# Two transformer blocks in one kernel: weight parts around the norms in another order, function tables fetched early, and five groups of narrow leading products

## The chip, the cores and the metric

The kernel runs on one core of a Trainium2 chip. The metric is the device time of one execution in microseconds (us); lower is better. The engines named below are PE (TensorE, the matrix products, with its weight loads shown apart as PEld), DVE (VectorE), ACT (ScalarE), POOL (GpSimd) and SP (SyncE, which issues most DMAs). Each runs its own list of instructions in order and waits on semaphores for the others.

## The reference, cut to what matters

Two blocks of two layers each run one after the other on 256 tokens of width 1024. The change touches only the second block, where a stream x and a context stream ctx go through a mixer and a convolutional feed-forward network:

```python
def second_block(x, c, ctx, ...):
    for layer in range(2):
        last = layer == 1
        h, h_c = modulate(x, ...), modulate(ctx, ...)      # RMS norm, gain, shift
        if layer % 2 == 0:
            y, y_c = even_mixer(h, ...), even_mixer(h_c, ...)
        else:
            q, k, v = qkv_heads(h, ...); q_c, k_c, v_c = qkv_heads(h_c, ...)
            y = _merge(neighbourhood_attention(q, k, v, k_c, v_c, rpb)) @ odd_w_o[i]
        x = x + g1 * y
        x = x + g2 * conv_ffn(modulate(x, ...), w_up, conv_w, conv_b, w_down)
        if not last:
            ctx = ctx + cg1 * y_c
            ctx = ctx + cg2 * conv_ffn(modulate(ctx, ...), ...)
    return x

def conv_ffn(h, w_up, conv_w, conv_b, w_down):
    a = h @ w_up                                # gate and value, 2816 wide each
    g = (three taps of gate along the tokens) + conv_b
    return (silu(g) * val) @ w_down
```

## The kernel before

**Products.** Each fp32 product is made of three products in the 4-byte format fp32r: a weight tile is split into a high part `w_hi` (ACT, a copy, line 1650, function `high`) and a low part `w_lo` (DVE, a subtraction, line 2299, function `low`), and so are the activations (`h_hi` and `h_lo`, `f_hi` and `f_lo`). Per 128 rows of the contraction PE then does three matmuls of 128 weight columns on 256 moving columns: `w_lo` with high, `w_hi` with low, `w_hi` with high. A unit is one weight tile of 128 x 2048 numbers, that is eight chunks `c` of 256 columns; 24 matmuls give one output of 128 x 256. SP loads the raw tile of unit u when PE is through with unit u - 4 (four slots); `high` and `low` of unit u + 2 stand in the lists of ACT and DVE at unit u, unless the list says "ahead".

**Order.** `end_order()` writes the second block out by hand as the list `END`, and each engine walks this list and issues its own share of every entry. A "unit" does the products of one tile; a "part" does the products of one tile for one stream `s` (0 is x, 1 is ctx). The kinds used here are `eo` (the output weights of the even mixer, four tiles), `up0` and `down0` (feed-forward of the first layer, both streams), `nq`, `nk`, `nv` (query of x alone, key and value of both streams in the second layer), `wo`, `up1` and `down1` (the second layer, x alone). PE's results go to three PSUM banks, `banks_g`, in turn; `bank_empty(k)` waits until the job three before has been read out.

**The norms.** Each norm has a tag ("01" after the even mixer, "10" after the first feed-forward, "11" after `wo`) and a stream. Its steps are, in the order of the chain:

- "part" or "unit" ends on PE; DVE adds the gated result to the stream (lines 2354 and 2446);
- "squares" (ACT, line 1775) and "sums" (DVE, line 2468) for each of the eight chunks;
- "norm sum": PE sums over the width (line 1057, four matmuls of one column), ACT takes the root (line 1782), DVE the reciprocal (line 2474);
- "norm spread": PE spreads the result over the partitions (line 1065), ACT copies it (line 1789);
- "chunk" 0 to 7: POOL or DVE multiplies (lines 1961, 2332), ACT and DVE make the high and the low part (lines 1798, 1801, 1805, 2486, 2489). The products behind the norm wait for these chunk by chunk.

Two of the norms' sums stand inside the products of another tile (`SUMS_INSIDE`), and for "01" of stream 1 `up_first` places them: unit `up0` 0 is done for stream 0 first (two jobs of 24 matmuls), the norm sum stands at chunk 3 of the second job, the norm spread behind it, then 24 matmuls of `up0` 1 for stream 0, and then the products of `up0` 0 for stream 1. `up_second` ends `up0` 1: 24 matmuls for stream 1, then, once its bank is empty, the 48 of its second job.

**ACT's function tables.** ACT loads a table when the next function needs another one than the one present (instruction ACT_TABLE_LOAD); the build puts the load directly ahead of that instruction. In the second block the root, silu and exp each need their own.

**The heads.** At "qk squares" of q, half 0, ACT waits for the last chunk of norm "10" of stream 1, issues three DMAs of constants and four of the bias table (lines 1835 to 1837 and 1659), and then squares the queries (line 1848). PE sums these squares behind unit `nk` 0 ("qk sum", line 1328).

Of the kernel before, what the change touches and what calls it, by code (L numbers as in the profile page):

```python
# [17 lines left out]
ACT = mybir.ActivationFunctionType  # L18
# [263 lines left out]

SUMS_INSIDE = {("eo", 0, 1): ("01", 0), ("down0", KC + 4, 1): ("10", 0)}
# [7 lines left out]
def end_order():  # L291
# [79 lines left out]
    chunks("01", 0, 0, 4)  # L371
    part("eo", 1, 1, 2, 3)
    chunks("01", 0, 4, KC)
    order.append(("ahead", "up0", 0))
    part("eo", 2, 1, 4, 5)
    order.append(("ahead", "up0", 1))
    part("eo", 3, 1, 6, 7)
    norm("01", 1)
    ffn(0)
    order.append(("unit", "nq", 0))  # L380
    order.append(("norm sum", "10", 1))
    order.append(("unit", "nq", 1))
    order.append(("norm spread", "10", 1))
    chunks("10", 1, 0, 4)
    order.append(("unit", "nq", 2))
    chunks("10", 1, 4, KC)
    order.append(("unit", "nq", 3))
# [66 lines left out]
def program(nc, ins, out, known):  # L454
    with ExitStack() as ctx:
# [329 lines left out]
        def _(pe):  # L785
# [256 lines left out]

            def products(to, wh, wl, ah, al, c, m0, s_, kcs):

                for n, (w, a) in enumerate(((wl, ah), (wh, al), (wh, ah))):
                    mm = nc.tensor.matmul(to, w[:, c, m0:m0 + P], a[:, c, s_ * SEQ:s_ * SEQ + SEQ],  # L1046
                                          start=c == 0 and n == 0, stop=c == kcs - 1 and n == 2)
                return mm
# [50 lines left out]
            def up_second():  # L1099


                u = END_U[("up0", 1)]
                wh, wl = halves(u)
                k0, k1 = (END_JOBS[("up0", 1, j)] for j in range(2))
                for c in range(KC):
                    last = products(bank_g[k0 % BANKS][:, SEQ:2 * SEQ], wh, wl, h2_hi, h2_lo, c, 0, 1, KC)
                last.then_inc(pe_steps, pe_.step(f"job{k0}"))
                bank_empty(k1)
                for s_ in range(2):
                    for c in range(KC):  # L1110
                        last = products(bank_g[k1 % BANKS][:, s_ * SEQ:s_ * SEQ + SEQ], wh, wl, h2_hi, h2_lo, c, P,
                                        s_, KC)
                last.then_inc(pe_steps, pe_.step(f"job{k1}", f"unit{u}"))

            for what, *arg in END:
                if what == "part":
# [28 lines left out]
                    for m in range(wide // P):  # L1145
                        for c in range(kcs):
                            if (kind, i, j, m) == ("eo", 0, 0, 0):
                                pe.wait_ge(dve_steps, dve_.at(f"a lo{c}" if c < 4 else f"b lo{c - 4}"))
                            if (kind, i, j) in SUMS_INSIDE and (m, c) == (wide // P - 1, 4):
                                norm_sum(*SUMS_INSIDE[(kind, i, j)])  # L1150
                            last = products(gb[:, m * SEQ:m * SEQ + SEQ], wh, wl, f_hi, f_lo, c, m * P, j, kcs)
# [37 lines left out]
                elif what == "unit":  # L1189
# [41 lines left out]
                    for j in range(end_jobs(kind)):  # L1231
# [14 lines left out]
                        else:  # L1246
                            chunks = 1 if nt == 512 or down else 2
                            for m, s_ in [(m, s_) for m in range(chunks) for s_ in range(n_s)]:
                                m0 = (j * chunks + m) * P
                                to = gb[:, (m + s_) * SEQ:(m + s_ + 1) * SEQ]  # L1250
                                for c in range(kcs):
                                    if a_ready and j == 0 and m == 0 and s_ == int(kind == "nk"):

                                        pe.wait_ge(dve_steps, dve_.at(a_ready[c]))
                                    for n, (w, a) in enumerate(((wl, ah), (wh, al), (wh, ah))):
# [143 lines left out]
        def _(act):  # L1399
# [277 lines left out]
            for what, *arg in END:  # L1677
                if what == "ahead":
# [27 lines left out]
                elif what == "unit":  # L1706
# [9 lines left out]
                    if u + AHEAD < len(END_UNITS):  # L1716
                        high(u + AHEAD)
                    if up:
# [3 lines left out]
                        if i >= 2:  # L1722
# [4 lines left out]
                                             ).then_inc(act_steps, act_.step(f"conv{ly} {i}"))  # L1727
                        if not first:
# [39 lines left out]
                elif what == "squares":  # L1768
                    tag, c, s_ = arg

                    kind = {"01": "eo", "10": "down0", "11": "wo"}[tag]
                    job = END_JOBS[(kind, c // 2, 0 if tag == "11" else s_) if kind != "down0" else
# [192 lines left out]
        def _(dve):  # L1965
# [376 lines left out]
            for what, *arg in END:  # L2342
                if what == "ahead":
# [59 lines left out]
                elif what == "unit":  # L2403
# [9 lines left out]
                    if u + AHEAD < len(END_UNITS):  # L2413
                        low(u + AHEAD)
                    if up:
# [5 lines left out]
                        for tap, to, of in ((0, slice(1, SEQ), slice(0, SEQ - 1)), (2, slice(0, SEQ - 1), slice(1, SEQ))):  # L2421
# [3 lines left out]
                                dve_steps, dve_.step(f"conv{ly} {i}", *([f"empty{k}"] if ly == 0 else [])))  # L2425
                        if not first:
# [186 lines left out]
```

## Time and profile before

| | |
|---|---|
| median of 2 runs | 1659.8 us (1659.29 to 1660.32) |
| profiled execution, its own time | 1658.59 us |
| its span, first to last instruction | 1656.8 us |
| around the span | 1.8 us |
| PE busy | 1594.2 us, 96% |
| DVE busy | 954.7 us, 58% |
| ACT busy | 761.5 us, 46% |
| POOL busy | 136.8 us, 8% |

Positions below are microseconds from the start of the span. The second block's even mixer ends near 880, its first feed-forward runs to about 1250, the projections to 1371, the attention to 1430, and the last feed-forward to the end.

### The profile page before, as it was taken

The page shows a single profiled execution, that of the slowest core. Times are in us where ns is not written, and L with a number is a line of the kernel's source. Part 1 is how long each engine was busy: PE and PEld are TensorE (multiplying, and loading weights), DVE is VectorE, ACT ScalarE, POOL GpSimd, SP SyncE. Part 2 cuts the span into 40 slices and gives each one's busy share as a digit, 9 for nine tenths or more (in the row PEclk, how much of TensorE's full clock was granted, in tenths as well). Part 3 has the DMA queues.
Part 4 walks back from the last instruction along what each step waited for, and adds up shares of the span by engine and source line. Part 5 has one row for each costly group of instructions (what it writes and reads, how often), then busy time and mean ns, then how long its engine had stood idle before and what let it go on. Part 6 is the DMA issues. An engine that isn't in the chain of part 4 may idle for free.

```text
span 1656.8 us, 32145 instructions
## 1 busy us (share of the span) xinstructions
PE 1594.2 (96%) x13979; PEld 1504.7 (91%) x13979; DVE 954.7 (58%) x1196; ACT 761.5 (46%) x1146; POOL 136.8 (8%) x105
## 2 busy tenths in 40 slices
PE   6999999999999999999998999999999999989998
PEld 6998998989988998889898999999998996889998
DVE  6888566477886656554246443344344346667574
ACT  5554554455455554454245332233236426655453
POOL 0330000003120000000010000000011102000000
PEclk9999999999999999999999999999999999989999
DMA  7776666676766657722113323433235324245754
GB/s 262 229 237 219 206 196 213 229 242 224 232 226 204 213 195 233 273 77 77 52 52 102 90 74 90 123 98 95 80 95 181 100 87 90 69 147 152 219 171 124
DMA packets 330077, 259.91 MB, mean 157 GB/s; under 512 B 24017, under 2 KB 322513, under 8 KB 329938
## 3 DMA queue, kind: packets, MB, share of 16 engines
q1 hardware_dynamic: 312002, 252.47, 48.1%
q10 hardware_dynamic: 17936, 5.40, 1.5%
q8 instruction: 110, 1.80, 0.4%
q14 instruction: 29, 0.24, 0.0%
HBM read 256.80 MB, written 1.05 MB: 156 GB/s over the span
## 4 chain that ended last, share of the span: by engine, by line
PE 73%; DVE 14%; ACT 8%; issue 3%; DMA 2%; SPq 0%; DVEq 0%; POOL 0%; ACTq 0%
PE banks_g L1256 31%; PE banks_g L876 17%; PE banks_g L866 4%; DVE w_lo L2299 3%; PE banks_g L1243 3%; PE banks_g L1046 3%; ACT w_hi L1650 3%; DVE w_lo L2023 2%; PE banks_g L899 2%; PE banks_g L1139 2%; ACT w_hi L1454 1%; PE bank_s L994 1%; PE banks_g L858 1%; PE bank_t L1007 1%; DVE conv L2423 1%
## 5 line engine op out<-in xcount | busy, mean ns | idle before, releaser
L1256 PE MATMUL banks_g<-h_hi,w_lo 128*128 128x256 f32 x1296 | 360.2, 278 | 1.5 <-DVE h_lo L2486 1.1
L1256 PE MATMUL banks_g<-h_hi,w_hi 128*128 128x256 f32 x1296 | 358.8, 277 | 0.0
L1256 PE MATMUL banks_g<-h_lo,w_hi 128*128 128x256 f32 x1296 | 358.8, 277 | 0.0
L2299 DVE TENSOR_TENSOR w_lo<-raw,w_hi 128x2048 fp32r<-128x2048 f32 (+1 forms) x100 | 208.0, 2080 | 118.1 <-ACT w_hi L1650 117.8
L2023 DVE TENSOR_TENSOR w_lo<-raw,w_hi 128x2048 fp32r<-128x2048 f32 x92 | 211.8, 2302 | 92.6 <-ACT w_hi L1454 92.5
L1256 PEld LDWEIGHTS banks_g<-h_hi,w_lo 128*128 128x128 f32 x1296 | 243.8, 188 | 4.0 <-DVE h_lo L2486 1.7
L1256 PEld LDWEIGHTS banks_g<-h_hi,w_hi 128*128 128x128 f32 x1296 | 243.7, 188 | 0.0
L1256 PEld LDWEIGHTS banks_g<-h_lo,w_hi 128*128 128x128 f32 x1296 | 243.3, 188 | 0.1
L876 PE MATMUL banks_g<-h_hi,w_lo 128*128 128x256 f32 x800 | 227.5, 284 | 0.0
L876 PE MATMUL banks_g<-h_lo,w_hi 128*128 128x256 f32 x800 | 223.0, 279 | 0.0
L876 PE MATMUL banks_g<-h_hi,w_hi 128*128 128x256 f32 x800 | 223.0, 279 | 0.0
L1650 ACT ACTIVATE w_hi<-raw 128x2048 fp32r<-128x2048 f32 (+1 forms) x100 | 173.3, 1735 | 73.6 <-DMA raw<-w_down 49.8
L1454 ACT ACTIVATE w_hi<-raw 128x2048 fp32r<-128x2048 f32 x96 | 182.9, 1906 | 0.9 <-DMA raw<-w_branch 0.9
L876 PEld LDWEIGHTS banks_g<-h_hi,w_lo 128*128 128x128 f32 x800 | 151.0, 189 | 8.4 <-issue 4.0
L876 PEld LDWEIGHTS banks_g<-h_hi,w_hi 128*128 128x128 f32 x800 | 151.0, 189 | 0.0
L876 PEld LDWEIGHTS banks_g<-h_lo,w_hi 128*128 128x128 f32 x800 | 150.4, 188 | 0.0
L1256 PE MATMUL banks_g<-f_hi,w_lo 128*128 128x256 f32 x504 | 140.6, 279 | 3.7 <-DVE f_lo L2317 2.2
L1256 PE MATMUL banks_g<-f_lo,w_hi 128*128 128x256 f32 x504 | 140.2, 278 | 0.0
L1256 PE MATMUL banks_g<-f_hi,w_hi 128*128 128x256 f32 x504 | 140.1, 278 | 0.0
L876 PE MATMUL banks_g<-o_hi,w_lo 128*128 128x256 f32 x480 | 135.4, 282 | 0.0
L876 PE MATMUL banks_g<-o_lo,w_hi 128*128 128x256 f32 x480 | 133.3, 278 | 0.0
L876 PE MATMUL banks_g<-o_hi,w_hi 128*128 128x256 f32 x480 | 133.2, 278 | 0.0
(379 smaller groups left out, 3255.8 us busy)
## 6 DMA issues: line engine op xcount, KB each, us to landing
raw<-w_in SPq DMA_DIRECT2D x76, 1024.0 KB, 5.1
ada_raw<-ada_w SPq DMA_DIRECT2D x48, 1024.0 KB, 7.5
raw<-w_up SPq DMA_DIRECT2D x88, 512.0 KB, 4.7
raw<-w_down SPq DMA_DIRECT2D x32, 704.0 KB, 4.4
raw<-w_branch SPq DMA_DIRECT2D x12, 1024.0 KB, 5.1
raw<-qkv SPq DMA_DIRECT2D x12, 1024.0 KB, 5.0
raw<-w_out SPq DMA_DIRECT2D x8, 1024.0 KB, 5.0
raw<-even_in SPq DMA_DIRECT2D x6, 1024.0 KB, 5.0
```

The costliest lines, as they stand in the source:

```text
L858: last = nc.tensor.matmul(ov[:, m, :], w[:, c, m * P:m * P + P], a[:, c, :], start=(m, c, n) == (0, 0, 0), stop=(m, c, n) == (1, KC - 1, 2))
L866: last = nc.tensor.matmul(ov[:, t, :], a[:, c, t * P:t * P + P], w[:, c, :], start=c == 0 and n == 0, stop=c == KC - 1 and n == 2)
L876: last = nc.tensor.matmul(ov[:, m, :], w[:, c, m0:m0 + P], a[:, a0 + c, :], start=c == 0 and n == 0, stop=c == kcs - 1 and n == 2)
L899: last = nc.tensor.matmul(gb[r, 0:256], s_cols[:, c, s0:s0 + 32], aw[:, c, :], start=c < 4, stop=c >= 4)
L1046: mm = nc.tensor.matmul(to, w[:, c, m0:m0 + P], a[:, c, s_ * SEQ:s_ * SEQ + SEQ], start=c == 0 and n == 0, stop=c == kcs - 1 and n == 2)
L1139: last = nc.tensor.matmul(gb[:, m * 256:m * 256 + 256], a[:, c, t0:t0 + P], w[:, c, :], start=(m, c, n) == (0, 0, 0), stop=(m, c, n) == (1 ...
L1243: last = nc.tensor.matmul(gb[:, tt * 256:tt * 256 + 256], a[:, c, t0:t0 + P], w[:, c, :], start=c == 0 and n == 0, stop=c == KC - 1 and n ...
L1256: last = nc.tensor.matmul(to, w[:, c, m0:m0 + P], a[:, c, s_ * SEQ:s_ * SEQ + SEQ], start=c == 0 and n == 0, stop=c == kcs - 1 and n == 2)
L1454: nc.scalar.activation(w_hi[:, u % SLOTS, :], raw[:, u % SLOTS, :], ACT.Copy).then_inc(act_steps, act_.step(f"hi{u}"))
L1650: nc.scalar.activation(w_hi[:, u % SLOTS, 0:n], raw[:, u % SLOTS, 0:n], ACT.Copy).then_inc(act_steps, act_.step(f"hi{u}"))
L2023: nc.vector.tensor_tensor(w_lo[:, u % SLOTS, :], raw[:, u % SLOTS, :], w_hi[:, u % SLOTS, :].bitcast(F32), ALU.subtract).then_inc(dve_step ...
L2299: nc.vector.tensor_tensor(w_lo[:, u % SLOTS, 0:n], raw[:, u % SLOTS, 0:n], w_hi[:, u % SLOTS, 0:n].bitcast(F32), ALU.subtract).then_inc(dv ...
```

## The change

It makes five edits, all in the second block.

1. Around norm "01" the entry "ahead", which meant `high` on ACT and `low` on DVE, is split in two ("ahead hi", "ahead lo"). ACT's part of `up0` 0 now stands before part `eo` 1 of stream 1, that of `up0` 1 where it stood; DVE's part of `up0` 1 now stands behind part `eo` 3.
2. At the units `up0` 0 and 1, `high` and `low` of the tile two further on stand behind the first step of the convolution and no longer ahead of it (`late`).
3. At the end of the first feed-forward the norm sum of "10", stream 1, stands behind `nq` 1 and no longer behind `nq` 0, its spread behind `nq` 2, its chunks 0 to 3 behind that, `nq` 3 next, and chunks 4 to 7 last.
4. ACT gets three one-column instructions with the root at chunk 6 of stream 0 of each norm, and one with exp in unit `nv` 3; the table load now stands ahead of them.
5. `narrow` issues five matmuls of 80 weight columns on 256 moving columns ahead of the products of `eo` 1 (stream 0), `eo` 2 (stream 1), `up0` 1 (stream 1), `wo` 1 and `up1` 1. They write into the bank that the next matmul starts afresh, so their values are not used.

```diff
+NARROW = 5
+NARROWED = {("eo", 1, 0, 0, 0), ("eo", 2, 1, 0, 0), ("wo", 1, 0, 0, 0), ("up1", 1, 0, 0, 0)}
...
-    order.append(("ahead", "up0", 0))
+    order.append(("ahead lo", "up0", 0))
...
     ffn(0)
     order.append(("unit", "nq", 0))
+    order.append(("unit", "nq", 1))
     order.append(("norm sum", "10", 1))
...
+            def narrow(to, wh, ah, s_):
+                for c in range(NARROW):
+                    nc.tensor.matmul(to[0:80, :], wh[:, c, 16 * c:16 * c + 80], ah[:, c, s_ * SEQ:s_ * SEQ + SEQ],
+                                     start=True, stop=True)
...
             def up_second():
...
+                narrow(bank_g[k0 % BANKS][:, SEQ:2 * SEQ], wh, h2_hi, 1)
                 for c in range(KC):
...
+                            if (kind, i, j, m, c) in NARROWED:
+                                narrow(gb[:, 0:SEQ], wh, f_hi, j)
...
+                                    if (kind, i, s_, m, c) in NARROWED:
+                                        narrow(to, wh, ah, s_)
...
-                    if u + AHEAD < len(END_UNITS):
+                    late = kind == "up0" and i < 2
+                    if u + AHEAD < len(END_UNITS) and not late:
                         high(u + AHEAD)
+                    if (kind, i) == ("nv", 3):
+                        act.wait_ge(act_steps, act_.last())
+                        nc.scalar.activation(m_root[:, 0:1], eps[:, :], ACT.Exp).then_inc(
+                            act_steps, act_.step("exp table"))
...
+                        if late:
+                            high(u + AHEAD)
...
+                    if c == KC - 2 and s_ == 0:
+                        act.wait_ge(act_steps, act_.last())
+                        nc.scalar.activation(token_root[:, 0:1], eps[:, :], ACT.Sqrt).then_inc(
+                            act_steps, act_.step("sqrt table"))
...
+                        if late:
+                            low(u + AHEAD)
```

The line numbers in the rows of the changed kernel are its own: 2299 there is 2330, 2354 is 2385, 2468 is 2502, 2474 is 2508, 1650 is 1668, 1756 is 1782, 1782 is 1813, 1789 is 1820, 1798 is 1829, 1801 is 1832, 1046 is 1059.

DVE before, from the ctx update after part `eo` 2 of stream 1 to the reciprocal of norm "01", stream 1 (`c_t` is the ctx stream, `h_122` the squares and their sum):

```order
L2299 TENSOR_TENSOR w_lo<-raw,w_hi 128x2048
L2354 SCALAR_TENSOR_TENSOR c_t<-banks_g,mod,c_t 128x256 x2
L2468 TENSOR_TENSOR h_122<-h_122 128x256 x2
L2299 TENSOR_TENSOR w_lo<-raw,w_hi 128x2048
L2354 SCALAR_TENSOR_TENSOR c_t<-banks_g,mod,c_t 128x256 x2
L2468 TENSOR_TENSOR h_122<-h_122 128x256 x2
L2474 RECIPROCAL token_rstd<-token_root 128x2
```

The same place in the changed kernel:

```order
L2330 TENSOR_TENSOR w_lo<-raw,w_hi 128x2048
L2385 SCALAR_TENSOR_TENSOR c_t<-banks_g,mod,c_t 128x256 x2
L2502 TENSOR_TENSOR h_122<-h_122 128x256 x2
L2385 SCALAR_TENSOR_TENSOR c_t<-banks_g,mod,c_t 128x256 x2
L2502 TENSOR_TENSOR h_122<-h_122 128x256 x2
L2330 TENSOR_TENSOR w_lo<-raw,w_hi 128x2048
L2508 RECIPROCAL token_rstd<-token_root 128x2
```

The low part of `up0` 1 has moved from ahead of the last ctx update and the last two sums to behind them.

ACT before, from chunk 7 of norm "10", stream 1, to the squares of the queries (the `w_hi` row is `nk` 1, the `q_n` row reads out `nq` 3):

```order
L1801 ACTIVATE h_hi<-h_122 128x256
L1650 ACTIVATE w_hi<-raw 128x2048
L1756 ACTIVATE q_n<-banks_g 128x512
L1835 DMA head_sum<-head_sum 128x256
L1836 DMA head_spread<-head_spread 128x256
L1837 DMA window<-window 128x256
L1659 DMA bias_159<-rpb 64x16x64 x2
L1659 DMA bias_160<-rpb 64x16x64 x2
L1848 ACTIVATE qk_sq<-q_n 128x1024 x2
```

The same place in the changed kernel:

```order
L1829 ACTIVATE h_122<-h_122,mod,m_gain 128x256
L1832 ACTIVATE h_hi<-h_122 128x256
L1866 DMA head_sum<-head_sum 128x256
L1867 DMA head_spread<-head_spread 128x256
L1868 DMA window<-window 128x256
L1677 DMA bias_159<-rpb 64x16x64 x2
L1677 DMA bias_160<-rpb 64x16x64 x2
L1879 ACTIVATE qk_sq<-q_n 128x1024 x2
```

A tile's high part and a read-out that stood between the last chunk and the DMAs now stand ahead of chunk 4.

PE in the changed kernel, between the last products of `up0` 0 and the first of `up0` 1, both for stream 1 (before, the row of 80 columns is not there):

```order
L1059 MATMUL banks_g<-h_lo,w_hi 128x256
L1059 MATMUL banks_g<-h_hi,w_hi 128x256
L1053 MATMUL banks_g<-h_hi,w_hi 80x256 x5
L1059 MATMUL banks_g<-h_hi,w_lo 128x256
L1059 MATMUL banks_g<-h_lo,w_hi 128x256
```

Five narrow matmuls have come in ahead of the 24 of `up0` 1.

## Rows read from the trace of the kernel before

**Rows 1.** The page, part 1, whole span.

```profile
PE 1594.2 (96%) x13979; PEld 1504.7 (91%) x13979; DVE 954.7 (58%) x1196; ACT 761.5 (46%) x1146; POOL 136.8 (8%) x105
```

**Rows 2.** Whom PE waited for, 835 to 1657: us in total, times, longest.

```profile
PE bank_m L1057 <- DVE h L2468: 8.5, 3, 3.7
```

**Rows 3.** The chain that ended last: start us, us, what.

```profile
372.42 5.76 PE banks_g L876 x48
378.63 2.82 PE bank_m L935 x24
381.45 5.44 PE banks_g L876 x48
...
751.84 22.63 PE banks_g L1256 x192
...
905.97 307.36 PE banks_g L1256 x2712
```

**Rows 4.** PE in order of time, 856 to 901; waits in brackets.

```profile
856.66 0.71 PE L1065 MATMUL bank_t<-ident,token_rstd 128*128 128x128 f32 x4 [0.42 <-DVE token_rstd L2474]
...
877.94 0.28 PE L1046 MATMUL banks_g<-h_hi,w_hi 128*128 128x256 f32 x1
881.90 0.58 PE L1057 MATMUL bank_m<-ones,h 128*128 128x1 f32 x4 [3.68 <-DVE h L2468]
...
885.40 0.94 PE L1065 MATMUL bank_t<-ident,token_rstd 128*128 128x128 f32 x4
...
900.24 0.39 PE L1046 MATMUL banks_g<-h_hi,w_lo 128*128 128x256 f32 x1 [1.51 <-DVE conv L2423]
```

**Rows 5.** DVE in order of time, 877 to 900.

```profile
877.05 2.29 DVE L2299 TENSOR_TENSOR w_lo<-raw,w_hi 128x2048 fp32r<-128x2048 f32 x1 [1.16 <-ACT w_hi L1650]
879.45 0.88 DVE L2354 SCALAR_TENSOR_TENSOR c_t<-banks_g,mod,c_t 128x256 f32<-128x256 f32 x2
880.80 0.95 DVE L2468 TENSOR_TENSOR h<-h 128x256 f32<-128x256 f32 x2 [0.48 <-ACT h L1775]
...
894.45 0.42 DVE L2486 TENSOR_TENSOR h_lo<-h,h_hi 128x256 fp32r<-128x256 f32 x1 [0.46 <-ACT h_hi L1801]
...
898.66 1.53 DVE L2423 SCALAR_TENSOR_TENSOR conv<-banks_g,vec,conv 128x510 f32<-128x510 f32 x2
```

**Rows 6.** Stretches: busy PE, PEld, DVE, ACT, POOL, then the granted clock, DMA.

```profile
882.70:886.00 3.30, 3.30 (x18) 3.30 (x17) 0.17 (x1) 0.14 (x1) 0.00 (x0) 0.50 0.00 0
...
1456.20:1466.30 10.10, 5.86 (x23) 5.22 (x24) 4.90 (x10) 5.52 (x11) 3.33 (x4) 0.50 0.20 61
```

**Rows 7.** PE in order of time, 1255 to 1286.

```profile
1255.70 0.61 PE L1057 MATMUL bank_m<-ones,h 128*128 128x1 f32 x4 [1.72 <-DVE h L2468]
...
1285.06 1.07 PE L1328 MATMUL bank_m<-qk_sq,head_sum 128*32 128x256 f32 x16
```

**Rows 8.** ACT and its DMA queue in order of time, 1274 to 1285.

```profile
1274.25 0.34 ACTq L1835 DMA_DIRECT2D head_sum<-head_sum  x1
...
1275.85 6.39 ACTq L1659 DMA_DIRECT2D bias<-rpb  x4
1282.28 2.15 ACT L1848 ACTIVATE qk_sq<-q_n 128x1024 f32<-128x1024 f32 x2 [6.23 <-issue]
```

**Rows 9.** ACT's DMA queue, 1276 to 1278: packets, MB, share of 16 engines.

```profile
q10 hardware_dynamic: 130, 0.12, 18.7%
```

**Rows 10.** ACT in order of time, at two roots and at exp.

```profile
854.86 1.28 ACT L1782 ACT_TABLE_LOAD   x1 [2.99 <-PE bank_m L1057]
...
1374.65 0.69 ACT L1872 ACTIVATE near_p<-bank_s,near_max 128x512 f32<-128x512 f32 x1 [1.32 <-DVE near_max L2550]
...
1457.39 1.28 ACT L1782 ACT_TABLE_LOAD   x1 [1.83 <-PE bank_m L1057]
```

**Rows 11.** PE and DVE in order of time, at the end of `wo` 3.

```profile
1456.30 1.02 PE L1057 MATMUL bank_m<-ones,h 128*128 128x1 f32 x4 [3.06 <-DVE h L2468]
...
1453.93 0.88 DVE L2446 SCALAR_TENSOR_TENSOR x_t<-banks_g,mod,x_t 128x256 f32<-128x256 f32 x2
```

More of the change, by code:

```diff
@@ L371, in end_order @@
     chunks("01", 0, 0, 4)
+    order.append(("ahead hi", "up0", 0))
     part("eo", 1, 1, 2, 3)
     chunks("01", 0, 4, KC)
-    order.append(("ahead", "up0", 0))
+    order.append(("ahead lo", "up0", 0))
     part("eo", 2, 1, 4, 5)
-    order.append(("ahead", "up0", 1))
+    order.append(("ahead hi", "up0", 1))
     part("eo", 3, 1, 6, 7)
+    order.append(("ahead lo", "up0", 1))
     norm("01", 1)
@@ L380, in end_order @@
     order.append(("unit", "nq", 0))
+    order.append(("unit", "nq", 1))
     order.append(("norm sum", "10", 1))
-    order.append(("unit", "nq", 1))
+    order.append(("unit", "nq", 2))
     order.append(("norm spread", "10", 1))
     chunks("10", 1, 0, 4)
-    order.append(("unit", "nq", 2))
+    order.append(("unit", "nq", 3))
     chunks("10", 1, 4, KC)
-    order.append(("unit", "nq", 3))
     order += [("qk squares", "q", 0), ("qk squares", "q", 1)]
@@ L1677, in _ @@
             for what, *arg in END:
-                if what == "ahead":
+                if what in ("ahead", "ahead hi"):
                     high(END_U[tuple(arg)])
@@ L2342, in _ @@
             for what, *arg in END:
-                if what == "ahead":
+                if what in ("ahead", "ahead lo"):
                     low(END_U[tuple(arg)])
@@ L2412, in _ @@
                             multiply(ly, i - 1)
-                    if u + AHEAD < len(END_UNITS):
+                    late = kind == "up0" and i < 2
+                    if u + AHEAD < len(END_UNITS) and not late:
                         low(u + AHEAD)
```

## The prediction

> **What bounds the kernel now.** I read the busy shares first: PE is busy 96% of the span, DVE 58%, ACT 46% [rows 1]. So the end is set by PE's products, and an edit is worth what it takes out of PE's gaps or out of the spacing of its matmuls. Next, whom PE waits for in the part that the change touches: 8.5 us go to norm sums that wait for DVE's adding of squares, three times [rows 2]. The order of time then shows each: 3.7 us at 881.90 [rows 4], 1.7 us at 1255.70 [rows 7], 3.1 us at 1456.30 [rows 11]. Two of these cost more than themselves: behind them the granted clock stood at one half, 1.2 instead of 2.4 GHz, over 3.3 us and over 10.1 us [rows 6].
>
> Last, the spacing of matmuls of one shape on the chain that ended last. 2712 of them take 307.36 us, 113.3 ns each, but 192 of the same shape take 22.63 us, 117.9 ns each [rows 3]. PE thus has two spacings and keeps the one it is in. The rows show one place with 80-column matmuls: 48 wide ones ahead of it at 120 ns, 24 narrow ones at 117.5, 48 wide ones behind it at 113.3 [rows 3].
>
> **Norm "01", edits 1, 2, 4 and 5 together.** I replay this stretch in the times of before.
>
> - The root of stream 0 has its table load of 1.28 us [rows 10] ahead of time, in ACT's idle time before squares 6. The reciprocal comes 1.3 us sooner, and PE's spread no longer waits; with narrower spacing ahead of it the spread begins at about 855.65 instead of 856.66 [rows 4].
> - PE then does 48 matmuls of `eo` 1 (5.65), five narrow ones (0.59, at 117.5 each), 96 of `eo` 2 and 3 at 113.3 (10.9), restarts (0.2) and the 33 of `up0` 0 ahead of the norm sum (3.75): it reaches the norm sum at about 877.3, where before it stopped after 877.94.
> - DVE is where the old wait came from: the 2.29 us low part at 877.05 stood ahead of the last ctx update (879.45) and the sums that end at 881.75 [rows 5]. Now the update follows part `eo` 3, which ends near 873.4, behind the low part of `up0` 0 and the update of `eo` 2. It starts near 873.9, the squares end near 875.5, the sums near 876.2. That is 1.1 us before PE asks. The moved low part of `up0` 1 runs 876.2 to 878.5, and the reciprocal waits for it until 878.6; PE spreads at 879.55, after 15 more products, and needs the tile at 880.0. Both are met. So the 3.7 us wait goes, and the slow clock behind it, which held 15 matmuls and the spread, goes too.
> - What is late next is the chunk chain: from the spread at 885.40 (0.94 long) to the last low part, 894.45 plus 0.42, it took 8.5 us [rows 4, 5]. From 879.95 it ends at 888.4, and `up_second` begins at 889.2 instead of 895.7 (894.87 plus the last six products). Gain so far 6.5 us.
> - `up_second` waited 1.5 us at 900.24 [rows 4] for the bank that the convolution reads until 900.2. DVE did the low part of another tile ahead of it; the convolution alone takes 1.53 us [rows 5]. With that tile late, ACT (0.8) and DVE (1.5) are through at 891.7, and PE, with five narrow matmuls more, asks at 892.6. The tile moved back is ready at 894.4 and asked for 48 products on, at 898.1, so the cover is 3.7 us.
>
> PE thus starts the second job of `up0` 1 at 892.7 instead of 900.24: **7.5 us less**, the cost of the narrow groups at `eo` 2 and `up0` 1 included. The group at `eo` 1 of stream 0 stands ahead of a wait for its next low part and costs under 0.1. Bounds: if the chunk chain is slowed by 1.5 us, 6; if narrower spacing holds where I took 117.9, 8.
>
> **Norm "10", edit 3.** The wait of 1.7 us at 1255.70 is filled by `nq` 1, less some 0.4 until its low part is there. But everything behind the norm sum now comes 4.3 us later: the spread at 1266.2, the last chunk at 1278.5 instead of 1274.25. `nk` 0 needs stream 1 after 24 products, and its last chunks hold it up by some 1.2 us. Then comes a wait that was not there. ACT issues its seven DMAs only after the last chunk, from 1274.25 to 1282.24, and squares the queries after that, to 1284.43; PE came for the sum at 1285.06, 0.6 us later [rows 7, 8]. With the chunks 4.3 us later the squares end at 1288.7, if the issuing takes as long, while PE comes at 1284.7. Queued behind ACT's squares are the high part of `nk` 2 and the read-outs of `nk` 0; these have over 2 us of cover. How long the issuing takes is the unknown. Four bias transfers took 6.39 us [rows 8], partly because another tile's load held the rings (ACT's queue had 18.7% of the DMA engines [rows 9]); that load is over before the new place. As short as the first three issues (0.34 to 0.71 each) they would end the squares at 1285.2, and the price is 0.2 us; unchanged it is 3.7. The order of the transfers stays and the load goes, so I take the middle, **1.9 us more**. A half clock behind it, as after the wait at 881.90, would add up to 1.7; the gap is shorter, 2.3 us, so I leave it to the range.
>
> **The other tables.** At "11" the load at 1457.39 [rows 10] sits on the chain alone, PE idle on both sides: **1.3 us less**. The slow stretch there [rows 6] starts and ends where it will, and moving it can cost or give 1.7 us; I add **0.4**. At "10" the root's load is hidden already, since PE does other products until 1233.4. At exp it is hidden too: the exp at 1374.65 waited for a maximum from DVE [rows 10]. Both are worth nothing; their cover is ACT's idle time.
>
> The Trainium skill ("ScalarE: Activation LUTs", section "What ACT_TABLE_LOAD costs") puts a switch at 1.28 us and as much again for a drain, 2.66 in all. By that, an estimate, the two tables on PE's path would be worth up to 2.8 us more. The rows speak against it: each load took 1.28 us, and the root followed at once.
>
> **The narrow groups at `wo` 1 and `up1` 1.** PE's last update at `wo` 3 starts at 1453.93 behind a low part of DVE [rows 11], 0.8 us after PE was through, so 0.6 us more on PE costs nothing, and neither does the closer spacing give anything. `up1` is paced by ACT and DVE alike. Nothing either way.
>
> **Sum.** -7.5 + 1.9 - 1.3 + 0.4 = -6.5 us on the profiled execution of 1658.6 us. The median of the runs is 1659.8, 1.2 above it, so the changed kernel comes to 1653.3 us, 0.4% less.
>
> **The rivals.**
>
> - *The long stream falls into the wide spacing.* The 2712 matmuls that follow `up_second` run at 113.3 ns now, which they took up after the bank wait at 900.24. That wait goes; the stream then hangs on the five narrow ones. Should it stay at 117.9, it pays 2712 x 4.6 ns = 12.5 us: 1665.8 us, **slower than before**. It decides from 1,400 matmuls on, which eat the gain of 6.5. For it: the stretch ahead of 895 is in the wide spacing. Against it: behind the 24 narrow ones the spacing was narrow, though five are fewer.
> - *The wait only moves.* The late tiles of `up0` 2 and 3, or the reciprocal behind the moved low part, hold PE again at `up_first` or `up0` 2. With half of the 7.5 us lost: 1657 us. For it: ACT and DVE have 1 us of cover at the norm sum. Against it: each later tile has over 3 us.
> - *No wait at the query sums, and more.* The issuing shrinks to its floor and the stretches of `nq` and `nk` take the narrow spacing (some 400 matmuls x 4.6 ns): 1649.8 us.
> - *The spacing has one value.* [...] In this kernel's terms the narrow groups then buy nothing: from the rows, 96 + 33 matmuls x 4.6 ns = 0.6 us are missing at `eo` 2 and 3, 1653.9 us. The rows show two spacings, so it has little weight and lies inside the range.
>
> **How the numbers follow.** Forecast 0.62, long stream wide 0.14, wait moves 0.12, more gain 0.09, one value 0.03. The forecast's own range is 1650 to 1657.5: query sums 0.2 to 5.4 instead of 1.9, clock at "11" 1.7 either way, "01" 6 to 8. With the third and fourth rival the range is 1648.5 to 1660; only the long stream and a few tails lie outside. All cases lie within 2% (33 us), which is about what a measurement of this kernel can tell from no change: faster 0.01, same 0.98, slower 0.01.
>
> **What would show it.** In the changed profile: no wait ahead of the norm sum near 877 and a full clock there; the second job of `up0` 1 near 892.7 without a wait for the convolution; a new wait for ACT's squares ahead of the query sums of 0.5 to 4 us; no table load between norm sum and root at "11"; 2712 matmuls in 307 us. The prediction is wrong if that stream takes 319 us, or if the query sums wait and the clock halves too.

## The result, and the profile after

The changed kernel takes 1668.0 us (median of 11 executions, 1665.1 to 1671.8); the kernel before took 1659.8 beside it (10 executions, 1656.3 to 1663.7). The ratio is 1.0054, 95% interval 1.0041 to 1.0067: half a per cent slower, where 0.4% faster was predicted. The profiled execution took 1672.1 us with a span of 1670.3.

Part 1 of the page answers to [rows 1]:

```profile
PE 1613.7 (97%) x14004; PEld 1524.4 (91%) x14004; DVE 952.4 (57%) x1196; ACT 761.5 (46%) x1150; POOL 136.8 (8%) x105
```

PE is busy for 19.5 us more with only 25 matmuls more. PE's idle time in the span even fell, from 62.6 to 56.6 us. So the loss isn't a wait: PE does the same products more slowly. Whom PE waited for, 835 to 1657, answers to [rows 2]; the first figure is the total, then times and the longest:

```profile
PE bank_m L1070 <- DVE h L2502: 2.8, 1, 2.8
...
PE bank_m L1346 <- ACT qk_sq L1879: 2.7, 2, 2.3
```

The waits for the norm sums fell from 8.5 us to 2.8, and a wait for ACT's squares of the queries has come. The loss stands in the chain that ended last (start, us, what), which answers to [rows 3]:

```profile
830.25 5.66 PE banks_g L1059 x48
...
903.13 319.41 PE banks_g L1274 x2712
1222.54 3.90 PE banks_g L1059 x33
...
1309.82 11.08 PE banks_g L1274 x96
...
1480.64 124.95 PE banks_g L1274 x1080
...
1633.15 29.37 PE banks_g L1274 x234
```

The same 2712 matmuls that took 307.36 us now take 319.41, 117.8 ns each instead of 113.3. Four more pieces of the chain of before, for the same places:

```profile
826.89 5.67 PE banks_g L1046 x48
...
1213.33 3.75 PE banks_g L1046 x33
...
1297.86 11.50 PE banks_g L1256 x96
...
1470.29 43.53 PE banks_g L1256 x384
...
1622.22 26.80 PE banks_g L1256 x234
```

Taking the starts of one from those of the other tells where the 13.5 us between the two spans come from:

| stretch | before | changed | difference |
|---|---|---|---|
| up to part `eo` 0 of stream 0 (826.89, 830.25) | 826.9 | 830.3 | +3.4 |
| from there to the long stream (905.97, 903.13) | 79.1 | 72.9 | -6.2 |
| the long stream, 2712 matmuls | 307.4 | 319.4 | +12.0 |
| norm "10" and the query sums, to unit `nk` 1 | 84.5 | 87.3 | +2.8 |
| to the first product of `up1` 1 (1470.29, 1480.64) | 172.4 | 170.8 | -1.6 |
| to the last 234 matmuls | 151.9 | 152.5 | +0.6 |
| those and the end | 34.6 | 37.1 | +2.6 |

The first row lies ahead of the change, so it is scatter between two executions. The same products stood 0.9 us later at 370 and 2.1 us later at 514; between them the changed kernel's profile has a stretch at half clock that before's does not have. The rest came near 718, where such a stretch lasted longer. These are windows (busy PE, PEld, DVE, ACT, POOL, granted clock, DMA), the first of the changed kernel at the first place, where before was at full clock, the others of before and then of the changed kernel near 718:

```profile
493.30:496.70 3.40, 3.40 (x18) 3.40 (x17) 2.86 (x3) 0.41 (x2) 0.00 (x0) 0.50 0.53 187
```
```profile
718.80:725.60 6.80, 4.90 (x23) 4.93 (x24) 5.43 (x16) 4.12 (x8) 0.00 (x0) 0.50 0.00 0
```
```profile
718.50:728.70 10.20, 8.86 (x43) 8.81 (x43) 7.48 (x16) 5.83 (x12) 0.00 (x0) 0.50 0.00 0
```

The edits did what they were made for at norm "01". PE, in order of time, which answers to [rows 4]:

```profile
859.82 0.60 PE L1078 MATMUL bank_t<-ident,token_rstd 128*128 128x128 f32 x4
...
881.70 0.50 PE L1070 MATMUL bank_m<-ones,h 128*128 128x1 f32 x4
...
883.91 0.61 PE L1078 MATMUL bank_t<-ident,token_rstd 128*128 128x128 f32 x4
...
893.90 0.74 PE L1053 MATMUL banks_g<-h_hi,w_hi 128*80 128x256 f32 x5
894.48 0.28 PE L1059 MATMUL banks_g<-h_hi,w_lo 128*128 128x256 f32 x1
...
897.31 0.28 PE L1059 MATMUL banks_g<-h_hi,w_lo 128*128 128x256 f32 x1
```

There are no brackets: PE waits neither at the first spread, nor at the norm sum, nor at 897.31, the start of the second job of `up0` 1. DVE now does the last update and the sums ahead of the low part ([rows 5] before), and the clock is full where it was half [rows 6]:

```profile
878.04 0.88 DVE L2385 SCALAR_TENSOR_TENSOR c_t<-banks_g,mod,c_t 128x256 f32<-128x256 f32 x2
879.40 0.95 DVE L2502 TENSOR_TENSOR h<-h 128x256 f32<-128x256 f32 x2 [0.48 <-ACT h L1806]
880.27 2.29 DVE L2330 TENSOR_TENSOR w_lo<-raw,w_hi 128x2048 fp32r<-128x2048 f32 x1
```
```profile
881.70:885.00 3.30, 3.30 (x31) 3.30 (x30) 1.47 (x3) 0.26 (x1) 0.00 (x0) 1.00 0.37 112
```

At the query sums ACT and PE show the new wait, which answers to [rows 7, 8]:

```profile
1288.90 5.79 ACTq L1677 DMA_DIRECT2D bias<-rpb  x4
1294.74 2.15 ACT L1879 ACTIVATE qk_sq<-q_n 128x1024 f32<-128x1024 f32 x2 [7.66 <-issue]
```
```profile
1295.94 0.64 PE L1346 MATMUL bank_m<-qk_sq,head_sum 128*32 128x256 f32 x8 [2.28 <-ACT qk_sq L1879]
1297.03 0.64 PE L1346 MATMUL bank_m<-qk_sq,head_sum 128*32 128x256 f32 x8 [0.45 <-ACT qk_sq L1879]
```

At norm "11" the table load left the chain between norm sum and root, which answers to [rows 10]:

```profile
1463.12 1.28 ACT L1801 ACT_TABLE_LOAD   x1
1464.42 0.20 ACT L1801 ACTIVATE token_root<-eps 128x1 f32<-128x1 f32 x1
1466.44 0.72 ACT L1806 ACTIVATE h<-x_t 128x256 f32<-128x256 f32 x2 [1.82 <-DVE x_t L2480]
1468.60 0.26 ACT L1813 ACTIVATE token_root<-bank_m,eps 128x2 f32<-128x2 f32 x1 [1.44 <-PE bank_m L1070]
```

### The profile page after: what moved, and what is told of

The parts are those of the page before. It is cut to its first block, busy times and chain, and to the rows that moved or that the text cites. A ratio compares the mean times of both kernels' runs of the same rounds, so it can differ in the third digit from the quotient of the medians.

```text
span 1670.3 us, 32199 instructions
## 1 busy us (share of the span) xinstructions
PE 1613.7 (97%) x14004; PEld 1524.4 (91%) x14004; DVE 952.4 (57%) x1196; ACT 761.5 (46%) x1150; POOL 136.8 (8%) x105
## 4 chain that ended last, share of the span: by engine, by line
PE 78%; DVE 11%; ACT 6%; issue 2%; DMA 1%; ACTq 0%; SPq 0%; DVEq 0%; POOL 0%
PE banks_g L1274 34%; PE banks_g L882 17%; PE banks_g L1059 4%; PE banks_g L872 4%; PE banks_g L1259 3%; DVE w_lo L2054 2%; PE banks_g L905 2%; PE banks_g L1153 1%; DVE w_lo L2330 1%; ACT w_hi L1668 1%; PE bank_s L1000 1%; PE bank_t L1013 1%; ACT w_hi L1472 1%; PE bank_t L1321 1%; PE bank_o L1027 1%
## 5 line engine op out<-in xcount | busy, mean ns | idle before, releaser
L1274 PEld LDWEIGHTS banks_g<-h_lo,w_hi 128*128 128x128 f32 x1296 | 246.9, 191 | 0.1
L882 PEld LDWEIGHTS banks_g<-h_lo,w_hi 128*128 128x128 f32 x800 | 151.0, 189 | 0.0
```

The lines of the kernel that those rows point to most:

```text
L882: last = nc.tensor.matmul(ov[:, m, :], w[:, c, m0:m0 + P], a[:, a0 + c, :], start=c == 0 and n == 0, stop=c == kcs - 1 and n == 2)
L1274: last = nc.tensor.matmul(to, w[:, c, m0:m0 + P], a[:, c, s_ * SEQ:s_ * SEQ + SEQ], start=c == 0 and n == 0, stop=c == kcs - 1 and n == 2)
```

## The experiments

In what follows "narrow" is the spacing of 113.3 ns and "wide" that of 117.8; a "group" is the run of matmuls with few weight columns. Edits are against the changed kernel unless the text says against before. Ratios are against the kernel before, timed in the same set of runs on the same chip; the changed kernel itself was in none of these sets, so a comparison with it goes by way of before.

### Groups and reordering apart

**no_narrow**: the groups left out.

```diff
-NARROW = 5
+NARROW = 0
```

> The changed kernel without any of the five narrow groups. Theory 1 (the narrow groups leave PE in the wide spacing of 118 ns, five times out of five in the changed profile): the stream of some 2,800 matmuls behind the second tile of the first feed-forward runs at 113.3 ns, the first second-layer group too, and the time falls by 12 to 15 us below the changed kernel, to about 1654, 5 below the kernel before. Theory 2 (the wide spacing comes from the bank wait that was removed, whatever stands ahead of the stream): the stream stays at 118 ns, the time falls by the 2.9 us of the 25 narrow matmuls at most, to 1665.

**narrow_only**: before, with the five groups and nothing else (`narrow` and its calls as in the change).

> The kernel before plus the five narrow groups alone. Theory 1: the stream of 2,700 matmuls goes from 113.3 to 118 ns, the time rises by 12 to 16 us over the kernel before, to about 1673. Theory 2: the bank wait ahead of the stream's larger part is still there, and a restart behind it puts the stream at 113.3 ns; the time rises by at most 2 us.

**no_up0_narrow**: only the group ahead of `up0` 1 left out.

```diff
             def up_second():
...
-                narrow(bank_g[k0 % BANKS][:, SEQ:2 * SEQ], wh, h2_hi, 1)
```

> The changed kernel without the one narrow group that stands ahead of the second feed-forward tile; the four others stay. Theory 1: this one group holds nearly the whole loss; the stream runs at 113.3 ns and the time is about 1656, 12 below the changed kernel. The four others cost under 2 us together. Theory 2: the stream stays wide, time as changed.

**norm01**: no groups, and the order of the query units of before.

```diff
-NARROW = 5
+NARROW = 0
...
-    order.append(("unit", "nq", 1))
     order.append(("norm sum", "10", 1))
-    order.append(("unit", "nq", 2))
+    order.append(("unit", "nq", 1))
     order.append(("norm spread", "10", 1))
     chunks("10", 1, 0, 4)
-    order.append(("unit", "nq", 3))
+    order.append(("unit", "nq", 2))
     chunks("10", 1, 4, KC)
+    order.append(("unit", "nq", 3))
```

> The kernel before plus the new order around the norm after the even mixer, the two late tiles and the early tables; without the narrow groups and with the old order around the projections of the queries. The replay puts it 7.5 us lower from the norm, 1 us of which was narrow groups and comes on top, and 1.3 us lower from the table: about 1651. If the new order of the query projections were worth something after all, it would be slower than the kernel with all orders and no narrow groups; by the replay it is 2 us faster than that one.

These medians hide something: nearly every kernel's executions fell into two groups 11 to 16 us apart.

| kernel | median, us | ratio (95%) | lower executions | upper executions |
|---|---|---|---|---|
| before (32 executions) | 1662.4 | | 19, median 1659.3 | 13, median 1672.6 |
| no_narrow | 1653.8 | 0.9950 (0.9914 to 0.9986) | 7, 1652.9 | 5, 1664.1 |
| narrow_only | 1661.1 | 0.9981 (0.9946 to 1.0015) | 9, 1661.1 | 1, 1677.1 |
| no_up0_narrow | 1658.4 | 0.9957 (0.9923 to 0.9992) | 7, 1655.7 | 3, 1668.7 |
| norm01 | 1649.7 | 0.9921 (0.9884 to 0.9959) | 7, 1648.9 | 2, 1662.5 |

The long stream is what differs. All four of these profiles were taken on lower executions and have it at 307.36 us. In narrow_only the group ahead of `up0` 1 goes wide as well (the 24 products behind it are 118 ns apart), but PE then stops for the bank, and restarts narrow:

```profile
898.43 0.75 PE L1051 MATMUL banks_g<-h_hi,w_hi 128*80 128x256 f32 x5
902.93 0.39 PE L1057 MATMUL banks_g<-h_hi,w_lo 128*128 128x256 f32 x1 [0.92 <-DVE conv L2453]
```
```profile
908.66 307.36 PE banks_g L1272 x2712
```

So the loss takes two edits together: the group that leaves PE wide (edit 5), and the late tiles that take away the bank wait behind it (edit 2).

### What a group does to the spacing

**probe**: against before, in each of the units `up0` 2 to 21 a group of its own size. In the table: columns, count, step of the weight address.

```diff
+NARROWED = {('up0', 2): (80, 5, 16), ('up0', 3): (80, 1, 16), ('up0', 4): (80, 2, 16), ('up0', 5): (80, 3, 16),
+            ('up0', 6): (80, 4, 16), ('up0', 7): (80, 6, 16), ... ('up0', 19): (80, 24, 0), ('up0', 20): (80, 5, 0)}
...
+                                    if (kind, i) in NARROWED and (j, s_, m, c) == (0, 0, 0, 0):
+                                        narrow(to, wh, ah, s_, NARROWED[(kind, i)])
```

> The kernel before, plus one group of extra matmuls ahead of each of the feed-forward units 2 to 21 of the first layer, each with another number and width: 80 columns times 5, 1, 2, 3, 4, 6, 7, 8, 10, 12, 16, 24, then five of 64, 96, 32, 48, 112 columns, then 80 columns times 24 and times 5 from one weight address, then five of 16. So far every group of five of 80 columns was followed by the wide spacing (14 of 14 in five profiles) and every group of 24 by the narrow one (12 of 12). Theory 1 (the number decides): after units with few the stream is at 118 ns, from some number on at 113.3. Theory 2 (the group of 24 has other operands, three in turn, and these decide): all groups of 80 columns leave the wide spacing, 24 too. Theory 3 (the width decides): some of the other widths leave the narrow spacing with five.

The chain of that profile:

```profile
907.28 11.31 PE banks_g L1272 x96
918.71 10.88 PE banks_g L1272 x96
929.83 10.88 PE banks_g L1272 x96
941.05 10.89 PE banks_g L1272 x96
952.40 10.88 PE banks_g L1272 x96
```

Five matmuls of 80 columns, the changed kernel's number, left PE wide (96 in 11.31 us, 117.8 each), though the 44 ahead of them were narrow. The single one behind it brought PE back (10.88, 113.3 each), and every other kind (counts from 2 to 24, five of 16 to 112 columns, five and 24 from one weight address) kept it narrow. Since most of these began narrow, the next run made each begin wide:

**probe_wide**: the same with a group of five in every even unit, and the size under test in the odd ones.

> As the first probe, but the even units 2 to 20 have the group of five of 80 columns, which puts the stream at 118 ns, and the odd ones the group under test: 80 columns times 1, 2, 3, 4, 6, 7, 8, one of 64 columns, one of 112, and 24 of 80. Theory 1, sharpened by the first probe (five is the one number that sets the wide spacing, all others set the narrow one): every odd unit runs at 113.3 ns and every even one at 118. Rival (the first probe's groups only kept a narrow spacing that was there already, since all but one of them found it): the odd units stay at 118 ns for most of the numbers.

```profile
906.71 11.31 PE banks_g L1272 x96
918.14 10.88 PE banks_g L1272 x96
929.61 11.31 PE banks_g L1272 x96
941.15 10.89 PE banks_g L1272 x96
952.62 11.31 PE banks_g L1272 x96
964.28 10.90 PE banks_g L1272 x96
...
999.01 73.49 PE banks_g L1272 x624
```

Behind the five in unit 10 the next 624 stay wide as well (117.8 each). Five went wide ten times of ten, from either spacing. From wide, 80 columns times 1, 2, 3, 4, 6 or 7, and 64 times 1, went back to narrow; 80 times 8, 112 times 1 and 80 times 24 stayed wide. The last speaks against the reading of [rows 3] on which the forecast rests: 24 matmuls do not make PE narrow whatever it was. (The 24 of those rows do lead to 113.3 in every profile read for it, before's and the changed kernel's among them; they read other operands.)

**order3_only**: before with the new order of the query units alone (the lines of norm01's diff, the other way round).

> The kernel before with the new order of the query projections alone. By the replay a new wait for the squares of the queries of 0.5 to 4 us comes in (the changed kernel shows 2.4 plus 0.8) and the wait of 1.7 us at the norm sum goes: 1 to 3 us slower than before. Rival: the order is worth something and the wait in the changed kernel came from the earlier edits; then it is faster than before by up to 1.7 us. The profile decides, since executions scatter by more than that.

1661.7 us against 1659.0, ratio 1.0022 (0.9997 to 1.0047); lower executions alone 1661.5 against 1658.4. The profile has the wait:

```profile
1286.96 0.64 PE L1344 MATMUL bank_m<-qk_sq,head_sum 128*32 128x256 f32 x8 [1.96 <-ACT qk_sq L1877]
```

### One number changed

**n4**: the changed kernel with four matmuls in each group.

```diff
-NARROW = 5
+NARROW = 4
```

> The changed kernel with groups of four in place of five. Theory 1: each group is followed by the narrow spacing, the stream of 2,800 matmuls is at 113.3 ns in every execution, and the time is 13 to 15 us under the changed kernel, about 1653, with no executions some 13 us up as the kernels without a group have them. Rival (the group's presence, not its number, decides, and the probe's place was special): as the changed kernel, 1668.

1654.0 us, ratio 0.9935 (0.9903 to 0.9967), all 12 executions from 1648.7 to 1656.1. Against before's lower executions of its set (1657.4) that is 3.4 us faster, where the changed kernel, in another set, was 8.2 slower: one matmul fewer in each of five groups is worth 11.6 us, about what the stream pays. All five groups left PE narrow; PE around the one ahead of `up0` 1, then the chain:

```profile
887.90 0.62 PE L1053 MATMUL banks_g<-h_hi,w_hi 128*80 128x256 f32 x4
888.36 0.28 PE L1059 MATMUL banks_g<-h_hi,w_lo 128*128 128x256 f32 x1
```
```profile
896.69 307.36 PE banks_g L1274 x2712
```

**n1**: one matmul in each group (`NARROW = 1`).

> The changed kernel with groups of one. Theory 1: as with four, 0.3 us per group on PE's path less, so 1652 or just under, again without executions 13 us up. Rival: one is too few to change anything; then the executions split in two as without groups, about 1654 and 1667.

1659.9 us, ratio 0.9972 (0.9935 to 1.0009): 6 lower executions (median 1653.4) and 6 upper (1664.6). The profiled one took 1664.8 and has the long stream wide:

```profile
898.84 319.41 PE banks_g L1274 x2712
```

In this profile the spacing is wide behind all five single matmuls, behind some of them after a narrow stretch. At `eo` 2 of stream 1 the 48 ahead took 5.46 us and the 129 behind 15.20, 113.8 and 117.8 ns each:

```profile
862.83 15.20 PE banks_g L1059 x129
```

That is the opposite of what the single one did in the probes.

**best1**: an attempt to use the single matmul, which had led to narrow in both probes, at 14 places, in the order of norm01.

> The new order around the norm after the even mixer and the early tables, the old order of the query projections, and a single 80-column matmul at the second feed-forward tile and at 13 more places where profiles show stretches at 118 ns. By theory 1: 1.5 to 3 us under the version without any group (1650 in its lower executions), and none of its executions 13 us up; about 1648, the fastest of all. By the rival of groups of one: as that version, 1650 and 1662.

1664.5 us, ratio 0.9970 (0.9934 to 1.0006), 5 lower executions and 7 upper: a miss. One matmul in a group doesn't set the spacing reliably; what else it depends on wasn't found.

### Which part of the reordering pays

**best4**: four matmuls, and the order of the query units as in norm01.

> The changed kernel with groups of four in place of five and with the old order of the query projections. Since four leave PE in the narrow spacing in every execution, differences of 1 us can be read. If the new order of the query projections costs the 1 to 3 us of the replay, this is that much under the version with groups of four and all orders: about 1651.5, the fastest so far, with no executions 13 us up. If it costs nothing: 1654.

1649.7 us, ratio 0.9935 (0.9908 to 0.9962), all 10 executions from 1645.7 to 1654.7. It beats both kernels: 8.8 us below before's lower executions, where n4, in another set, was 3.4 below its own.

**best4_no_late**: best4 without edit 2.

```diff
-                    late = kind == "up0" and i < 2
+                    late = False
```

> As the one ahead, but the tiles of feed-forward units 2 and 3 stand ahead of the convolution again. The wait for the bank comes back, 1.5 to 1.8 us. It also comes behind the group of four, so the spacing of the long stream is open again: I expect the lower executions at 1653.5, and some 13 us up. If the wait doesn't matter to the spacing, all are at 1653.5.

1652.7 us, ratio 0.9946 (0.9917 to 0.9976): 10 executions with a median of 1652.1, two at 1660.8 and 1666.0. The profile is of the one at 1660.8. Its wait for the convolution is back. Behind its group of four PE was at 113.3 ns up to that wait, and the restart behind the wait went wide:

```profile
893.72 0.38 PE L1059 MATMUL banks_g<-h_hi,w_lo 128*128 128x256 f32 x1 [1.13 <-DVE conv L2455]
```
```profile
899.64 319.41 PE banks_g L1274 x2712
```

**best4_no_order**: best4 with the entries around norm "01" as before.

```diff
-    order.append(("ahead hi", "up0", 0))
...
-    order.append(("ahead lo", "up0", 0))
+    order.append(("ahead", "up0", 0))
...
-    order.append(("ahead hi", "up0", 1))
+    order.append(("ahead", "up0", 1))
     part("eo", 3, 1, 6, 7)
-    order.append(("ahead lo", "up0", 1))
```

> As the first, but the high and low parts of the two feed-forward tiles stand around the norm as before. The wait for the sums of 3.7 us comes back, with the half clock behind it: 4 to 5.5 us more, about 1656.5. The group of four is followed by no wait, so no executions 13 us up. If the stall had only moved in the new order, the difference is under 2 us.

1657.4 us, ratio 0.9959 (0.9929 to 0.9988), 7.7 above best4. The wait and the half clock behind it are back:

```profile
882.52 0.99 PE L1068 MATMUL bank_m<-ones,h 128*128 128x1 f32 x4 [4.25 <-DVE h L2500]
```
```profile
881.40:888.20 6.80, 5.68 (x26) 5.71 (x27) 1.41 (x4) 0.55 (x2) 0.00 (x0) 0.50 0.01 2
```

**before_n4**: the kernel before with one group of four ahead of `up0` 2, at the head of the long stream.

> The kernel before with one group of four 80-column matmuls ahead of feed-forward unit 2 of the first layer and nothing else. Of the executions of the kernel before on this chip about four in ten are some 15 us up. If these are the ones whose long stream fell into the wide spacing, and a group of four ends that, all executions are in the lower group: about 1658, none above 1666. If the upper executions have another cause, they stay.

1660.2 us, ratio 0.9991 (0.9968 to 1.0015), all 12 executions from 1655.1 to 1662.9, while before had 23 of 33 at a median of 1658.5 and 10 at 1672.4. The group doesn't make the lower executions faster (1660.2 against 1658.5); it takes the upper ones away.

**The two groups of executions are the two spacings of the long stream.** Of the 12 timed experiments, ten were profiled with the stream at 307.36 us, each time in the kernel's only or lower group of executions, and two (n1, best4_no_late) at 319.41, both in the upper one. Where four matmuls stand at the stream's head with no wait between, or right inside it (n4, best4, best4_no_order, before_n4), none of 46 executions was an upper one. Of before's 111 in the four sets 37 were. No kernel was profiled in both of its groups, and no upper execution of before was profiled, so for it this is inferred. The stream accounts for 12.0 of the some 14 us between its groups; where the rest lies wasn't seen.

## Why the prediction was wrong

**The step that failed** is the spacing of the long stream. The forecast let the stream hang on the five narrow matmuls and took from 24 others [rows 3] that they lead to 113.3 ns; it got 0.62, and its rival "the long stream falls into the wide spacing" 0.14. The five lead to 117.8: five of five groups in the changed kernel's profile, ten of ten in probe_wide. That the stream would take 319 us was also the first of the forecast's own signs of being wrong. The rival's price was right: predicted 12.5 us on the stream, 12.0 measured, and 1665.8 us where 1668.0 came. The range ended at 1660 and left it out. n4 shows the cause most sharply, since it differs in nothing but the count. It is also nearly the kernel that the forecast describes, with the groups leading to narrow, and it gained 3.4 us, not 6.5. The groups themselves cost more than I allowed (twenty matmuls of some 115 ns, 2.3 us; norm01 against best4, lower executions against those of before, 10.4 and 8.8, puts them at 1.6), and so does edit 3, below.

The inference was weak in a way that could be seen at the time: one row of 24 matmuls with other operands, and spacings that also differ where no group stands. Two more things it said were wrong. That PE "keeps the one it is in" holds only until a restart or an odd group. And the kernel before was taken to have one time; in the later sets a third of its executions were upper ones, by inference those with the slow stream, which the ten beside the changed kernel did not show. With the wait gone and no groups (no_narrow) 5 of 12 were; the five matmuls made it all 11 of 11, by their times, and the profiled execution has the wide stream.

**Norm "01"**: predicted -7.5, of it -6.5 up to `up_second` and the bank wait. In the profile, from the even mixer to the long stream, -6.2, although the 129 and 72 matmuls behind two groups were wide instead of narrow (0.9 us). By medians the reordering is worth 7.7 us (best4 against best4_no_order) and the late tiles 3.0 (best4 against best4_no_late; 2.4 for its lower executions alone), more than the 7.5 for both. Part of the excess is a half-clock stretch of 6.8 us in best4_no_order, where before had 3.3 [rows 6]. Reciprocal, spread and chunk chain went nearly as replayed: `up_second` begins at 893.9, which is 890.5 without the 3.4 us by which everything here came late, against 889.2 predicted and 895.7 before.

**Norm "10", edit 3**: predicted +1.9 with bounds 0.2 and 5.4. The wait came where it was put, 2.3 + 0.4 us, and the bias transfers took 5.79 us, near the old 6.39 and not the short floor; the middle was too kind to them. The load that the prediction blamed for part of the 6.39 us was gone, and in order3_only and n4 the four still took 5.47 and 5.72, so it explains under 1 us. The stretch cost 2.8 in the profile, 3.1 in order3_only's lower executions, 4.0 between the lower executions of no_narrow and norm01, which were timed in one set, and between n4 and best4 4.3 by medians (5.4 when each is set against before's lower executions). The edit is a loss of 3 to 5 us. The half clock that the prediction left to its range came behind this wait in the five other profiles with the edit (a clock of 0.50 over some 3.4 us in each, in order3_only's from 1287.8), though not in the changed kernel's. Kernels with the old order have one too in some profiles, at 1249.6 in best4, so it doesn't account for the difference.

**The tables**: predicted -1.3 at "11", +0.4 for the clock, nothing for exp and "10". From norm sum to the first product of `up1` it now takes 4.36 us (1467.90 to 1472.26) and took 6.34 (1456.30 to 1462.64), 2.0 less: the load's 1.3, and the rest where the norm sum and the spread ran at a higher clock (0.61 and 0.92 us instead of 1.02 and 1.22). The half clock there lasted 6.8 us in this profile, 10.1 before. The load stands where PE waits for nothing from it. No experiment takes this edit alone, so its size by medians is open. The drain that the Trainium skill names ("ScalarE: Activation LUTs", section "What ACT_TABLE_LOAD costs") has no place in the rows: the first root stands 0.02 us behind the load.

**The groups at `wo` 1 and `up1` 1**: predicted nothing. They went wide too. Behind the one at `up1` 1 PE stayed at 117.8 over some 500 matmuls, up to 1540.43, where the next one started only 0.25 us later, and went on at 113.3; that cost 2.3 us (500 x 4.5 ns), which the table hides, since before had a half-clock stretch of 3.4 us near 1531. The last 234 matmuls with the end took 2.6 us more, some 1 us of it by spacing (234 x 4.5 ns) and the rest in a half-clock stretch of 3.4 us near 1633. In a single profile that isn't told from chance.

**The rivals**: "one value" is out: two values, the same in every kernel. The Trainium skill ("TensorE: Matmul & The Clock Gate", section "Back-to-back issue gap") has a formula that gives 109 ns for 256 columns, but for a matmul by itself; for streams of weight load and matmul it gives measured figures at 128 and 512 columns alone, 81 and 131 ns. Both spacings here lie between those two, and neither is 109. "The wait only moves" didn't happen at norm "01". Without the groups and the query order (norm01, lower executions) the kernel is 10.4 us faster than before's lower executions, which beats even "more gain".

**Open**: why five and not four or six. Over all profiles five of 80 columns were followed by 117.8 in 25 places of 25 and four by 113.3 in 23 of 23, so this is no noise; what PE does inside no trace shows. It was not tried whether five of 80 goes wide with other moving columns.

## What to carry to other kernels

Where a matmul stream has two spacings, what it settles on can outweigh every wait removed: look at the mean gap of the long stretches before counting waits. A wait can be what resets a bad spacing, so removing it takes that away as well; it can also begin one (best4_no_late). A pattern seen with one count and other operands is no evidence for another: probe each size, from both spacings, in a run of its own. And before small edits are compared, time the kernel often enough to see whether its executions fall into groups, and compare like with like.

## What the runs showed of the hardware

- PE issues pairs of weight load and matmul (128 x 128 weights, 256 moving columns, 4 bytes) at 113.3 or at 117.8 ns at full clock and can hold either over 2712 of them (307.36 and 319.41 us). A long stretch with a mean between, as the changed kernel's 1080 in 124.95 us, changed from one to the other at a gap inside it.
- Five matmuls of 80 columns with stepping weight addresses were followed by 117.8 each time (25 of 25). Four were followed by 113.3 (23 of 23), until the next restart; as a cure they cost 0.46 us (887.90 to 888.36 in n4).
- Executions of one binary (before) fell into two groups 14 us apart, 37 of 111 in the upper one. That these are the two spacings of the long stream is inferred from other kernels' profiles: ten with the narrow stream in a lower group, two with the wide one in an upper.
- A table load costs 1.28 us, and 0.02 us later ACT runs the function.
- Four bias transfers held ACT for 5.79 us while it issued them, with no packet of another queue in that time; beside another tile's load they took 6.39.
